# Row factors of five norms moved behind the linears, half-angle tanh gates, and the MLP's square on ScalarE

## The chip, the cores and the metric

The kernel runs on one core of a Trainium2 chip. A core has TensorE (matrix products into eight PSUM banks of 128 partitions x 512 float32), VectorE, ScalarE, GpSimd (POOL in the profile) and SyncE, which issues most of the loads. The engines run apart from each other, each through its own list of instructions, and meet in semaphores. The metric is the device time of one execution in microseconds, the median of several runs.

## The reference

Three transformer layers over x of 512 rows and 1024 columns. The first has dilated attention, a gated convolution, attention over a memory of 256 rows, and an MLP of width 2816 with a depthwise convolution of three taps. The other two, cut to what matters here:

```
def rmsnorm(x, g):
    xf = x.astype(jnp.float32)
    y = xf * lax.rsqrt(jnp.mean(xf * xf, axis=-1, keepdims=True) + RMS_EPS)
    return (y * g.astype(jnp.float32)).astype(x.dtype)

def hybrid_layer(x, ...):
    h = rmsnorm(x, norm_mix)
    proj = h @ w_in        # q_a, k_a, v_a, f_a, q_b, kv_b, g_b, gate_a, gate_b
    o_a = fox_attention(...)           # 8 heads, causal, with a forget gate
    o_c, o_s, o_w = nsa_attention(...) # compressed, selected, window; q_b and k with partial rotation
    mixed = sigmoid(gate_a) * (o_a @ w_o_fox) + sigmoid(gate_b) * (o_n @ w_o_nsa)
    x = x + mixed @ w_out
    h = rmsnorm(x, norm_mlp)
    return x + jnp.square(jax.nn.relu(h @ w_up)) @ w_down
```

There are eight norms over rows of x or of the memory: numbers 0 and 1 at the start, 2 ahead of the first MLP, 3 and 4 in the second layer, 5 and 6 in the third, 7 at the end.

## The kernel before

Everything is held transposed: x lies in SBUF as eight chunks of 128 columns by 512 rows of the sequence, so a row's factor differs along the free dimension. A weight matrix comes in blocks of 128 output columns by 1024 inputs. SyncE loads them into a ring of three slots (w_raw), GpSimd splits each into w_hi (rounded, L336) and w_lo (the rest, L339), and `linear` on TensorE multiplies: for each of eight chunks three matmuls of 512 columns, w_hi by hi, w_hi by lo and w_lo by hi (L386 to L388), which is 24 for a block, all into one bank. The input of a linear is likewise held as a rounded part and a rest, such as hn_hi and hn_lo. The semaphore blocks_done counts blocks that TensorE has finished; `filled(t)` is its value at which output tile t is complete, and `took(t)` the semaphore of the engine that empties its bank. Output tiles go round banks 0 to 3, but for the gates' tiles, which all use bank 3.

The order of the work on each engine is written out by hand, and nothing reorders it. Where a norm stands behind a residual add:

- `add_residual` on VectorE adds each of eight output tiles to x (L1152); ScalarE squares the chunk, VectorE adds up the squares (`norm_add`, L1010);
- TensorE makes row sums (`norm_mean`, L418), ScalarE the root (L773), VectorE the reciprocal (L1015), TensorE spreads it over 128 partitions into bank 7 (`norm_spread`, L427);
- VectorE multiplies each chunk of x by gain and factor (L1022), ScalarE rounds it to hn_hi (L778), VectorE takes the rest, hn_lo (L1027); then `linear_pair` starts, which works on two tiles chunk by chunk.

A layer's input projections (`ph["in"]`) are, in order: two tiles for the compressed branch (cmp), one with the forget and branch gates, four kz, then four groups, each a product with compression weights (w1, L401) and four tiles: cp, v, qr (query to be rotated), and kr, kr, v, v. In step i TensorE does the linear of tile i, and then the small product of tile i-1 into bank 5 for the rotation (`rotate`, L451), which waits until the rotation before it is complete; VectorE finishes the rotation of tile i-2 in its step i (L1348 to L1354).

`attend` runs units of 128 queries of one head, with 128 to 512 keys. In the last 64 of a layer's 96 units, TensorE puts two chunks of a gate tile's linear behind each unit, so that four units fill one of sixteen tiles. ScalarE takes each as exp(-x) into sg (L792), and VectorE adds one and takes the reciprocal in four quarters (L1101, L1103), a quarter ahead of each unit. Later the two branches' output products are multiplied with them (L1393 to L1398). In the second and third layer's MLP ScalarE takes max(x, 0) and its square, VectorE squares again in full precision and takes the rest (L984, L986, L1407, L1409).

## Time and profile before

| | |
|---|---|
| median of 3 runs | 2533.56 us |
| lowest and highest run | 2531.5 and 2534.91 us |
| the profiled execution, its own time as its span | 2533.8 us |
| TensorE matmuls, busy | 2388.3 us (94%) |
| GpSimd, busy | 1511.9 us (60%) |
| VectorE, busy | 1485.1 us (59%) |
| ScalarE, busy | 604.6 us (24%) |
| TensorE waiting in the second layer's projections for L1329 | 7.0 us, once |

The span stands for the profiled execution's own time; no other time is given for it. Busy shares are means over stages with different limits. A row in order of time gives start and duration in microseconds, the engine, the line of the kernel and what it writes and reads; the bracket at its end is how long the engine sat idle before it and what ended that. The ends of matmuls are modelled; their starts are what to read. The granted clock of TensorE is given as a share of its full 2.4 GHz, so 0.5 is its other level of 1.2 GHz.

### The profile page before, as it was taken

To read this page: it belongs to the slowest core of one execution; us is meant where nothing else is said; L and a number is where in the kernel's file an instruction comes from. 1 tells how busy PE (TensorE), PEld (TensorE's weight loads), DVE (VectorE), ACT (ScalarE), POOL (GpSimd) and SP (SyncE) were. 2 spreads that over 40 slices of the span, in tenths; PEclk is the share of its full clock that TensorE was granted. 3 is DMA by queue.
4 is the path that set the end of the run, shared out by engine and by line. 5 is a ranking of instruction groups with operands and counts; after the bars stand their busy time and mean duration, and the time that the engine had idled before them with its cause. 6 is when DMAs were issued, how large, how long until landed. Compare 5 with 4: busy or idle time off the path is not lost.

```text
span 2533.8 us, 31054 instructions
## 1 busy us (share of the span) xinstructions
PE 2388.3 (94%) x11580; PEld 1947.6 (77%) x11580; DVE 1485.1 (59%) x1955; ACT 604.6 (24%) x1305; POOL 1511.9 (60%) x677
## 2 busy tenths in 40 slices
PE   4996999999998999999999999989999999999998
PEld 3674778888876778888778888768788887788886
DVE  6798646675142246998586084340559985770742
ACT  2214612221012134342121021121253431210210
POOL 3670059888865631435778788655403347697884
PEclk9998999999989999999999999899899999999999
DMA  4220023323322310111223333223201112233322
GB/s 167 75 75 17 1 67 100 99 92 100 108 83 83 117 51 17 45 48 59 91 74 101 93 98 100 83 80 104 75 9 49 44 51 92 75 101 99 99 92 75
DMA packets 53695, 195.88 MB, mean 77 GB/s; under 512 B 5952, under 2 KB 5952, under 8 KB 53312
## 3 DMA queue, kind: packets, MB, share of 16 engines
q1 hardware_dynamic: 51408, 187.72, 23.2%
q10 hardware_dynamic: 2160, 6.37, 0.7%
q8 instruction: 92, 1.51, 0.3%
q14 instruction: 35, 0.29, 0.0%
HBM read 191.97 MB, written 2.10 MB: 77 GB/s over the span
## 4 chain that ended last, share of the span: by engine, by line
PE 70%; DVE 25%; issue 3%; ACT 2%; POOL 1%; DMA 0%; DVEq 0%; SPq 0%; POOLq 0%; ACTq 0%
PE bank L386 19%; PE bank L388 19%; PE bank L387 19%; DVE sg L1103 4%; PE bank L478 3%; DVE sg L1101 3%; PE bank L509 3%; DVE cols L1115 2%; DVE cols L1129 2%; DVE conv_acc L1044 2%; PE bank L489 1%; DVE on L1134 1%; DVE tmp L1396 1%; DVE cmp_g L1303 1%; PE bank L451 1%
## 5 line engine op out<-in xcount | busy, mean ns | idle before, releaser
L336 POOL TENSOR_TENSOR w_hi<-w_raw,zero 128x1024 fp32r<-128x1024 f32 x336 | 658.9, 1961 | 968.5 <-PE bank L388 944.4
L339 POOL TENSOR_TENSOR w_lo<-w_raw,w_hi 128x1024 fp32r<-128x1024 f32 x336 | 855.5, 2546 | 26.4
L386 PE MATMUL bank<-hn_hi,w_hi 128*128 128x512 f32 x1632 | 668.1, 409 | 22.1 <-DVE hn_lo L1027 14.3
L388 PE MATMUL bank<-hn_hi,w_lo 128*128 128x512 f32 x1632 | 644.4, 395 | 0.0
L387 PE MATMUL bank<-hn_lo,w_hi 128*128 128x512 f32 x1632 | 643.9, 395 | 0.0
L386 PEld LDWEIGHTS bank<-hn_hi,w_hi 128*128 128x128 f32 x1632 | 312.3, 191 | 92.5 <-issue 22.5
L388 PEld LDWEIGHTS bank<-hn_hi,w_lo 128*128 128x128 f32 x1632 | 310.9, 191 | 67.5
L387 PEld LDWEIGHTS bank<-hn_lo,w_hi 128*128 128x128 f32 x1632 | 312.3, 191 | 64.8 <-issue 5.1
L1152 DVE TENSOR_TENSOR x<-bank,x 128x512 f32<-128x512 f32 x64 | 44.2, 691 | 467.3 <-PE bank L388 467.3
L386 PE MATMUL bank<-hid_hi,w_hi 128*128 128x512 f32 x688 | 267.7, 389 | 0.0
L387 PE MATMUL bank<-hid_lo,w_hi 128*128 128x512 f32 x688 | 267.7, 389 | 0.0
L388 PE MATMUL bank<-hid_hi,w_lo 128*128 128x512 f32 x688 | 267.7, 389 | 0.0
L1409 DVE TENSOR_TENSOR hid_lo<-t,hid_hi 128x512 fp32r<-128x512 f32 x64 | 177.2, 2768 | 2.2
L1407 DVE TENSOR_TENSOR t<-tmp 128x512 f32<-128x512 f32 x64 | 127.8, 1997 | 50.0 <-ACT tmp L984 47.3
L387 PEld LDWEIGHTS bank<-hid_lo,w_hi 128*128 128x128 f32 x688 | 129.1, 188 | 26.9
L386 PEld LDWEIGHTS bank<-hid_hi,w_hi 128*128 128x128 f32 x688 | 129.1, 188 | 26.8
L388 PEld LDWEIGHTS bank<-hid_hi,w_lo 128*128 128x128 f32 x688 | 129.1, 188 | 26.7
L798 ACT ACTIVATE pT<-bank 128x128 f32<-128x128 f32 (+2 forms) x240 | 108.8, 453 | 161.2 <-PE bank L489 160.8
L805 ACT ACTIVATE prow<-bank,cols 128x128 f32<-128x128 f32 (+1 forms) x208 | 108.4, 521 | 153.7 <-DVE cols L1115 151.4
L984 ACT ACTIVATE tmp<-bank 128x512 f32<-128x512 f32 x64 | 38.3, 598 | 435.0 <-PE bank L388 435.0
L1115 DVE TENSOR_REDUCE cols<-bank 128x1 f32<-128x128 f32 (+1 forms) x208 | 100.8, 484 | 61.5 <-PE bank L482 51.1
L489 PE MATMUL bank<-fc,prow 128*128 128x128 f32 x640 | 112.1, 278 | 21.7 <-ACT prow L805 21.7
(270 smaller groups left out, 3173.2 us busy)
## 6 DMA issues: line engine op xcount, KB each, us to landing
w_raw<-wstream SPq DMA_DIRECT2D x352, 512.0 KB, 3.4
x<-xT SPq DMA_DIRECT2D x4, 512.0 KB, 9.7
out<-yout ACTq DMA_DIRECT2D x8, 256.0 KB, 2.2
mem_x<-memT SPq DMA_DIRECT2D x1, 1024.0 KB, 16.0
lnc<-lncount ACTq DMA_DIRECT2D x1, 1024.0 KB, 4.8
cs<-trig ACTq DMA_DIRECT2D x2, 512.0 KB, 3.3
par<-params ACTq DMA_DIRECT2D x1, 707.5 KB, 6.3
fc<-fconst ACTq DMA_DIRECT2D x1, 592.0 KB, 8.6
```

The costliest lines, as they stand in the source:

```text
L336: nc.gpsimd.tensor_tensor(w_hi[:, slot, :], w_raw[:, slot, :], zeros, ALU.add).then_inc(w_rounded, 1)
L339: nc.gpsimd.tensor_tensor(w_lo[:, slot, :], w_raw[:, slot, :], w_hi[:, slot, :].bitcast(f32), ALU.subtract).then_inc(w_split, 1)
L386: nc.tensor.matmul(ps[bank][:, 0:cols_], wh, a_h, start=c == 0, stop=False)
L387: nc.tensor.matmul(ps[bank][:, 0:cols_], wh, a_l, start=False, stop=False)
L388: mm = nc.tensor.matmul(ps[bank][:, 0:cols_], wl, a_h, start=False, stop=c == chunks - 1)
L489: mm = nc.tensor.transpose(ps[4 + j % 2 * 1][:, c * P:(c + 1) * P], prow[:, j % 3, c * P:(c + 1) * P], ident)
L798: A(pT[:, j % 3, 0:w], ps[4 + j % 2][:, 0:w], ACT.Copy).then_inc(p_kept, 1)
L805: A(prow[:, i % 3, 0:w], src, ACT.Exp, scale=-1.0, bias=cols[:, 0, i % 64:i % 64 + 1], accum_out=cols[:, 1, i % 64:i % 64 + 1]).then_inc(r ...
L1103: link(V.reciprocal(sg[:, g, part], sg[:, g, part]))
L1115: V.tensor_reduce(mn, ps[i % 3][:, 0:w], AX.X, ALU.min).then_inc(row_min, 1)
L1407: link(V.tensor_tensor(t1[:, :], tmp[:, n % 3, :], tmp[:, n % 3, :], ALU.mult))
L1409: V.tensor_tensor(hid_lo[:, i, :], t1[:, :], hid_hi[:, i, :].bitcast(f32), ALU.subtract).then_inc(ff_lo, 1)
```

## The change

The rows' factors of norms 2 to 6 are no longer multiplied into the linear's input. `norm_ahead` on ScalarE and the extended `add_residual` on VectorE split x times the gain into hn_hi and hn_lo chunk by chunk, as residual adds complete, and the linear starts with these. The means stand in the pair behind chunk 3 and the spread behind chunk 7; ScalarE copies the spread factors from bank 7 to `rs`, and then, in the layers, issues the load of the angles that stood behind the norm before. `scale(t)` on VectorE multiplies every output tile by `rs` in place in its bank, in all 44 tiles of the first MLP's up product, in all projections and in all gate tiles; in the other MLPs the factor is part of the instruction that takes max(x, 0), which goes from ScalarE to VectorE, and the square in full precision goes from VectorE to ScalarE. The gates are tanh(x/2) on ScalarE; VectorE's mixing adds one in the same instruction as it multiplies, and the half is in the rounding. The first MLP's loop has its products one pair of tiles later. The first layer's mix_hi and mix_lo lie elsewhere in SBUF, since hn_hi and hn_lo are now written while they are read.

```
@@ TAKER
-                 "fox": "dve", "nsa": "dve", "relu": "act"}
+                 "fox": "dve", "nsa": "dve", "relu": "dve"}
@@ linear_pair, TensorE
+                    if n is not None and c == 3:
+                        norm_mean(n)
+                if n is not None:
+                    norm_spread(n)
@@ new, ScalarE
+            def norm_ahead(n, ts_):
+                for c in range(DC):
+                    act.wait_ge(dve_took, tiles[ts_[c]][6])
+                    A(hn_hi[:, c, :], x[:, c, :], ACT.Identity, scale=pcol(NORM_G[n], c)).then_inc(norm_hi, 1)
+                    if c >= 2:
+                        act.wait_ge(norm_acc, (DC - 2) * n + max(c - 2, 1))
+                    else:
+                        act.wait_ge(norm_sum, n)
+                    A(sq[:, c % 2, :], x[:, c, :], ACT.Square).then_inc(norm_sq, 1)
+                act.wait_ge(norm_sum, n + 1)
+                A(rt[:, 0:TT], ps[7][:, 0:TT], ACT.Sqrt, bias=pcol("eps")).then_inc(norm_rt, 1)
+                act.wait_ge(norm_row, n + 1)
+                A(rs[:, :], ps[7][:, :], ACT.Copy).then_inc(rs_kept, 1)
@@ gates, ScalarE
-                        act.wait_ge(blocks_done, filled(t))
+                        act.wait_ge(rs_applied, SCALED[t])
...
-                        A(sg[:, g, :], ps[3][:, :], ACT.Exp, scale=-1.0).then_inc(act_took, 1)
+                        A(sg[:, g, :], ps[3][:, :], ACT.Tanh, scale=0.5).then_inc(act_took, 1)
@@ new, VectorE
+            def scale(t):
+                dve.wait_ge(blocks_done, filled(t))
+                bank = ps[tiles[t][4]]
+                V.tensor_tensor(bank[:, :], bank[:, :], rs[:, :], ALU.mult).then_inc(rs_applied, 1)
@@ attend, VectorE
-                    g = None if gates_from is None else (i - gates_from - 1) // 4 - 1
-                    if g is not None and 0 <= g < len(gate_tiles) - 1:
...
-                            link(V.tensor_scalar(sg[:, g, :], sg[:, g, :], 1.0, None, ALU.add))
-                        part = slice(quarter * P, (quarter + 1) * P)
-                        link(V.reciprocal(sg[:, g, part], sg[:, g, part]))
+                    if gates_from is not None and gates_from < i <= u1 and (i - gates_from) % 4 == 0:
+                        scale(gate_tiles[(i - gates_from) // 4 - 1])
@@ add_residual, VectorE
-                    if n is not None and m >= 2:
+                    if n is not None and 2 <= m < DC - 1:
+                        norm_add(n, m - 1)
+                    if n is not None and n < 7:
+                        dve.wait_ge(norm_hi, DC * n + m + 1)
+                        V.scalar_tensor_tensor(out=hn_lo[:, m, :], in0=x[:, m, :], scalar=pcol(NORM_G[n], m),
+                                               in1=hn_hi[:, m, :].bitcast(f32), op0=ALU.mult,
+                                               op1=ALU.subtract).then_inc(norm_lo, 1)
+                    if n is not None and m == DC - 1:
                         norm_add(n, m - 1)
@@ projections, VectorE
                 for i in range(len(jobs) + 2):
+                    if i < len(jobs) and tiles[jobs[i]][0] != "w1":
+                        scale(jobs[i])
@@ mixing, VectorE
-                    if m == 1:
-                        link(V.tensor_scalar(sg[:, 15, :], sg[:, 15, :], 1.0, None, ALU.add))
-                        link(V.reciprocal(sg[:, 15, :], sg[:, 15, :]))
...
-                    V.tensor_tensor(mx_lo[:, m, :], tmp[:, m % 3, :], mx_hi[:, m, :].bitcast(f32),
-                                    ALU.subtract).then_inc(mix_split, 1)
+                    V.scalar_tensor_tensor(out=mx_lo[:, m, :], in0=tmp[:, m % 3, :], scalar=0.5,
+                                           in1=mx_hi[:, m, :].bitcast(f32), op0=ALU.mult,
+                                           op1=ALU.subtract).then_inc(mix_split, 1)
@@ MLP of layers 2 and 3, VectorE
+                            V.scalar_tensor_tensor(out=tmp[:, n % 3, :], in0=ps[tiles[up[i]][4]][:, :], scalar=0.0,
+                                                   in1=rs[:, :], op0=ALU.max, op1=ALU.mult).then_inc(dve_took, 1)
```

The order on VectorE in a layer's projections, at the rotation of the query tiles. Before, each rotation is three instructions in a row: times cosine, rotated part times sine, sum into qb.

```order
L1348 TENSOR_TENSOR t_116<-tmp,cs_102 128x512 [waits roped,fg_parts,rotated]
L1349 TENSOR_TENSOR tmp<-bank,cs_102 128x512 [waits dve_chain]
L1351 TENSOR_TENSOR qb<-t_116,tmp 128x512 [waits dve_chain]
L1348 TENSOR_TENSOR t_116<-tmp,cs_102 128x512 [waits roped,fg_parts,rotated]
L1349 TENSOR_TENSOR tmp<-bank,cs_102 128x512 [waits dve_chain]
```

Changed, with L1049 the scaling of a tile in its bank (the first row holds those of the tiles from the third kz to the third qr):

```order
L1049 TENSOR_TENSOR bank<-bank,rs 128x512 [waits blocks_done] x13
L1396 TENSOR_TENSOR t_116<-tmp,cs_102 128x512 [waits roped,fg_parts,rotated]
L1397 TENSOR_TENSOR tmp<-bank,cs_102 128x512 [waits dve_chain]
L1399 TENSOR_TENSOR qb<-t_116,tmp 128x512 [waits dve_chain]
L1049 TENSOR_TENSOR bank<-bank,rs 128x512 [waits blocks_done]
L1396 TENSOR_TENSOR t_116<-tmp,cs_102 128x512 [waits roped,fg_parts,rotated]
```

The rotation of the first qr tile now stands behind the scaling of the third, and that of the second behind the scaling of the fourth.

The order on VectorE in `attend`, between two gate tiles. Before, a unit is the minimum of its scores (L1115), the reciprocal of a sum, a gate factor and the output (L1134), and the gate's quarter stands ahead of it.

```order
L1101 TENSOR_SCALAR sg<-sg 128x512 [waits act_took]
L1103 RECIPROCAL sg<-sg 128x128 [waits dve_chain]
L1115 TENSOR_REDUCE cols<-bank 128x1 [waits scored,dve_chain]
L1126 RECIPROCAL cols<-cols 128x1
L1129 TENSOR_TENSOR cols<-cols,gates 128x1 [waits dve_chain]
L1134 SCALAR_TENSOR_TENSOR on<-bank,cols,on 128x64 [waits pv_done,dve_chain]
L1103 RECIPROCAL sg<-sg 128x128
```

Changed, the same place, where L1146 is the minimum and L1165 the output:

```order
L1165 SCALAR_TENSOR_TENSOR on<-bank,cols,on 128x64 [waits pv_done,dve_chain]
L1049 TENSOR_TENSOR bank<-bank,rs 128x512 [waits blocks_done]
L1146 TENSOR_REDUCE cols<-bank 128x1 [waits scored]
L1157 RECIPROCAL cols<-cols 128x1
L1160 TENSOR_TENSOR cols<-cols,gates 128x1 [waits dve_chain]
```

Five instructions on sg for every four units give way to one on the bank, which stands between the tile's last matmul and ScalarE's reading of it.

## Rows read from the trace of the kernel before

**Rows 1.** The page: busy time by engine; then shares of the chain by line.
```profile
PE 2388.3 (94%) x11580; PEld 1947.6 (77%) x11580; DVE 1485.1 (59%) x1955; ACT 604.6 (24%) x1305; POOL 1511.9 (60%) x677
...
PE bank L386 19%; PE bank L388 19%; PE bank L387 19%; DVE sg L1103 4%; PE bank L478 3%; DVE sg L1101 3%; PE bank L509 3%; DVE cols L1115 2%; DVE cols L1129 2%; DVE conv_acc L1044 2%; PE bank L489 1%; DVE on L1134 1%; DVE tmp L1396 1%; DVE cmp_g L1303 1%; PE bank L451 1%
```

**Rows 2.** TensorE in order of time at norm 2: start, duration, instruction, idle before.
```profile
359.01 1.05 PE L418 MATMUL bank<-fc,t 128*128 128x1 f32 x8 [2.58 <-DVE t L1010]
...
361.53 2.07 PE L427 MATMUL bank<-fc,ri 128*128 128x128 f32 x8 [0.57 <-DVE ri L1015]
365.99 0.76 PE L386 MATMUL bank<-hn_hi,w_hi 128*128 128x512 f32 x1 [2.39 <-DVE hn_lo L1027]
```

**Rows 3.** VectorE and ScalarE, same view: last residual tile; later tiles of the first MLP.
```profile
356.47 0.69 DVE L1152 TENSOR_TENSOR x<-bank,x 128x512 f32<-128x512 f32 x1 [2.95 <-PE bank L388]
...
385.20 0.78 ACT L908 ACTIVATE yrow<-bank,par 128x512 f32<-128x512 f32 x1 [0.48 <-PE bank L388]
390.64 0.78 ACT L908 ACTIVATE yrow<-bank,par 128x512 f32<-128x512 f32 x1 [4.66 <-PE bank L388]
```

**Rows 4.** TensorE in order of time behind the mixing; busy times and granted clock by stretch.
```profile
1223.59 0.50 PE L386 MATMUL bank<-mx,w_hi 128*128 128x512 f32 x1 [2.02 <-DVE mx L1398]
...
1224.00:1228.00 4.00, 4.00 (x13) 3.08 (x12) 0.69 (x1) 0.63 (x1) 3.29 (x2) 0.60 0.13 50
```

**Rows 5.** Order of time at norm 3, VectorE and ScalarE's queue; the page's issues (KB, landing).
```profile
727.92 0.69 DVE L1152 TENSOR_TENSOR x<-bank,x 128x512 f32<-128x512 f32 x1 [12.22 <-PE bank L388]
...
746.16 0.33 ACTq L921 DMA_DIRECT2D cs<-trig  x1
...
755.31 4.24 DVE L1303 TENSOR_TENSOR cmp_g<-cmp_t,par 128x496 f32<-128x496 f32 x2
762.07 5.36 DVE L1303 TENSOR_TENSOR cmp_g<-cmp_t,par 128x496 f32<-128x496 f32 x2 [2.53 <-ACT cmp_t L953]
767.35 0.28 DVE L1310 COPY z<-bank 128x128 f32<-128x128 f32 x1
...
769.26 2.34 DVE L1312 SCALAR_TENSOR_TENSOR z<-z 128x32 f32<-128x32 f32 x1
...
cs<-trig ACTq DMA_DIRECT2D x2, 512.0 KB, 3.3
```

**Rows 6.** Order of time in attention, TensorE, VectorE and ScalarE, first and a later gate tile.
```profile
979.83 0.47 PE L386 MATMUL bank<-hn_hi,w_hi 128*128 128x512 f32 x1
...
991.22 0.50 PE L386 MATMUL bank<-hn_hi,w_hi 128*128 128x512 f32 x1
...
1048.31 0.50 PE L386 MATMUL bank<-hn_hi,w_hi 128*128 128x512 f32 x1
...
1059.73 0.50 PE L386 MATMUL bank<-hn_hi,w_hi 128*128 128x512 f32 x1
...
988.05 0.69 DVE L1115 TENSOR_REDUCE cols<-bank 128x1 f32<-128x512 f32 x1 [2.00 <-PE bank L482]
...
990.57 0.60 ACT L792 ACTIVATE sg<-bank 128x512 f32<-128x512 f32 x1 [1.01 <-PE bank L388]
```

**Rows 7.** Order of time at rotations and at the end of the projections, three engines.
```profile
863.28 2.40 DVE L1348 TENSOR_TENSOR t<-tmp,cs 128x512 f32<-128x512 f32 x1 [79.10 <-PE bank L451]
...
868.55 1.02 PE L451 MATMUL bank<-tmp,fc 128*128 128x512 f32 x2
...
907.43 0.60 ACT L940 ACTIVATE sq<-bank 128x512 f32<-128x512 f32 x1 [6.54 <-PE bank L388]
...
910.22 0.28 DVE L1360 TENSOR_SCALAR t<-bank,par 128x62 f32<-128x62 f32 x1 [3.74 <-PE bank L704]
```

**Rows 8.** Order of time in the first MLP, then groups by line (count, busy, mean ns).
```profile
504.93 1.89 POOL L336 TENSOR_TENSOR w_hi<-w_raw,zero 128x1024 fp32r<-128x1024 f32 x1 [1.07 <-PE bank L388]
...
505.18 2.19 DVE L1273 TENSOR_TENSOR hid_lo<-tmp,hid_hi 128x512 fp32r<-128x512 f32 x1 [0.77 <-ACT hid_hi L913]
...
L1044 DVE SCALAR_TENSOR_TENSOR conv_acc<-conv_in,par,conv_acc 128x512 f32<-128x512 f32 x60 | 59.2, 1028 | 0.0
```

More of the change, by code:

```diff
@@ L269, in build @@
         NORM_AFTER = {2: OUT1, 3: DN1, 4: LIN[0]["out"], 5: LIN[0]["down1"], 6: LIN[1]["out"], 7: LIN[1]["down1"]}
+        SCALED = {}
+        for t in UP1 + [t for ph in LIN for t in ph["in"] + ph["gates"] if tiles[t][0] != "w1"]:
+            SCALED[t] = len(SCALED) + 1
         NORM_G = {0: "mix_g", 1: "mem_g", 2: "ffn_g", 3: "norm_mix0", 4: "norm_mlp0", 5: "norm_mix1",
@@ L918, in _ @@
                 ph = LIN[l]
-                norm(3 + 2 * l, x, hn_hi)
-                act.wait_ge(blocks_done, B_L + l * LAYER_BLOCKS)
+                norm_ahead(3 + 2 * l, LIN[0]["down1"] if l else DN1)
                 act.dma_start(cs2[:, :, :], trig2).then_inc(trig2_loaded, 16)
@@ L974, in _ @@
                     act.wait_ge(mix_full, DC * l + m + 1)
-                    A(mx_hi[:, m, :], tmp[:, m % 3, :], ACT.Copy).then_inc(mix_rounded, 1)
-                norm(4 + 2 * l, x, hn_hi)
+                    A(mx_hi[:, m, :], tmp[:, m % 3, :], ACT.Copy, scale=0.5).then_inc(mix_rounded, 1)
+                norm_ahead(4 + 2 * l, ph["out"])
                 for half in range(2):
@@ L1256, in _ @@
             add_residual(OUT1, 2)
[L1257 to L1258 removed]
+            norm_inverse(2)
+            dve.wait_ge(rs_kept, 1)
+            for j in range(22 + 1):
                 for k in range(2):
[L1260 to L1274 removed]
@@ new lines, in _ @@
+                    if j < 22:
+                        scale(UP1[2 * j + k])
+                    p_ = j - 1
+                    if p_ >= 0 and k == 0:
+                        dve.wait_ge(*took(UP1[2 * p_ + 1]))
+                        dve.wait_ge(ff_silu, p_ + 1)
+                        V.tensor_tensor(tmp[:, p_ % 3, :], yrow[:, (2 * p_) % 4, :], yrow[:, (2 * p_ + 1) % 4, :],
+                                        ALU.mult).then_inc(ff_full, 1)
+                    if p_ >= 0 and k == 1:
+                        dve.wait_ge(ff_full, p_ + 1)
+                        dve.wait_ge(ff_hi, p_ + 1)
+                        V.tensor_tensor(hid1_lo[:, p_, :], tmp[:, p_ % 3, :], hid1_hi[:, p_, :].bitcast(f32),
+                                        ALU.subtract).then_inc(ff_lo, 1)
@@ L1280, in _ @@
                 ph = LIN[l]
-                norm(3 + 2 * l, x, hn_hi, hn_lo)
                 dve.wait_ge(blocks_done, B_L + l * LAYER_BLOCKS)
```

133 lines of the change are left out of this document (69 added, 64 removed).

## The prediction

> **What bounds the kernel now.** I read the page's busy shares first, then the chain of waits, then, at each place that the diff touches, the order in time of TensorE and of the engine that feeds it. TensorE is busy 94% of the span [rows 1], so a part of the change counts only by what it does to TensorE's gaps. The page's chain also shows L1101 and L1103, the gates' reciprocals, with 3% and 4% of the span. That invites a wrong reading, and it is checked below.
>
> One weight block of 24 matmuls takes TensorE 5.44 us: that is the distance between two tiles in the first linear behind a norm, 385.20 to 390.64 [rows 3]. I write F for the moment at which a tile's last matmul is done.
>
> **Part 1, norms 2, 4 and 6: a gain of 25.** Before, TensorE waits for the last residual add, does the means at 359.01, the spread at 361.53, and starts the linear only at 365.99 [rows 2]. From the last residual tile (F = 356.47) to the third tile of the next linear (385.20) are 28.73 us [rows 3]. In the changed kernel the pair starts at F, since seven of its eight chunks are split already. The same stretch then holds 3 x 5.44 = 16.32 of linear, 2.0 for the sixteen instructions of the means (two rows like the first of rows 2, 1.05 each) and half of the spread's 2.07, which before ran at half clock: 19.4. The means stand behind chunk 3, at F + 5.44, and want the last addition of squares. On VectorE that is now queued behind the new subtraction, and both meet GpSimd's weight splitting: a VectorE addition with both inputs in SBUF that starts at 505.18, while GpSimd is in its L336 (504.93 to 506.82), takes 2.19 us and ends 0.55 behind GpSimd's end [rows 8]; the residual add, which reads a bank, takes 0.69 [rows 3]. The new subtraction reads x and hn_hi, both in SBUF, and an instruction of its kind took 2.34 for 32 columns with GpSimd at work [rows 5] and 1.03 for 512 with GpSimd idle [rows 8]. Two such per block put GpSimd's two instructions and VectorE's two in single file, 1.89 + 0.55 + 2.3 + 0.9 = 5.6 against 5.44, so they fall behind by some 0.15 a block, 1 us at the end. So 20.4 instead of 28.7: 8.3 each, 25 for the three. Bounds: 6.5 (the wait cools TensorE's clock) and 9.3 each.
>
> [...]
>
> **Part 2, norms 3 and 5: a gain of 6.** Here TensorE is not what the stage waits for. F is 727.9; the chain goes over cmp_g at 755.31 and 762.07 to the gate columns at 767.35 [rows 5]. In the new kernel the pair is done at F + 12.9 with the means in it. ScalarE copies the spread row (0.60, as L792 in rows 6) at about F + 15, and only then issues the load of the angles, which before it issued at 746.16, hidden [rows 5]; it takes 3.3 to land. VectorE's first scaling waits for it: F + 18.6. Behind that come 0.7 of scaling, four copies at 0.6, 4.8 of cmp_g, and again 0.7 + 2.4 + 5.3, then two scalings and the copy and turn of the gate tile, 2.0: F + 36.5. Before it was 767.35 - 727.9 = 39.5. So 2.9 each; bounds 0 and 8 (the load lands at once, the contended rows don't).
>
> **Part 3, the mixing of the two branches: nothing.** The reciprocal of the last gate goes from VectorE. Before, TensorE waited 2.02 for the last mx_lo, and for the four microseconds from 1224 its mean granted clock was 0.60, that is four fifths of them at 1.2 GHz instead of 2.4 [rows 4]. But the new mx_lo subtraction is again of the slower kind, two SBUF inputs: by the same single file VectorE is about 1 us late at the last tile and finishes it at F + 6.6, where before it did so at F + 6.7. Zero taken, +4 and -1 for a layer as bounds.
>
> **Part 4, the gates.** The reading of the chain is refuted by one comparison. The first gate tile's period, from 979.83 to 991.22, has no reciprocal, and VectorE waits for TensorE in it (2.00 at 988.05); it is 11.39 long. A later one, 1048.31 to 1059.73, has all of them and is 11.42 [rows 6]. So TensorE sets the pace with or without them, and 32 x 0.03 = 1 us is what their removal gives. At the end of attention VectorE's backlog goes, 1 us a layer. Together 3; upper bound 8.
>
> What is added does count. All gate tiles use bank 3, and the next may start when ScalarE has read the last. Before: F, then 0.60 of ScalarE (990.57), and TensorE goes on at 991.22, just what its other work takes. Now F + 0.04, scaling 0.69, 0.04, tanh 0.60, 0.04: 1.41 against 0.69. That is 0.72 for each of 15 passages in two layers: a loss of 21.6. The scaling works in place in a bank, which no row shows; with one bank operand it is 0.69, with it cheaper or dearer by a tenth the loss is 19 to 25. The order shows no table load around the tanh.
>
> **Part 5, the rotations: the largest loss.** In the layer's input projections VectorE rotates q and k. TensorE's rotation of tile i-1 follows its linear of tile i and waits until VectorE has finished rotation i-2, as there is one bank for it. Before, VectorE did that during the linear, and the wait was nothing (at 868.55 no idle) [rows 7]. Now `scale` of tile i stands ahead of it on VectorE, and waits for F of that very linear. So VectorE begins when TensorE has finished, and TensorE waits for all of it: 0.73 of scaling, then multiply, multiply, add. The first pays 0.69 three times, as GpSimd idles there: 3.0. The second and the one in k are in contention, as the multiply of 2.40 at 863.28 was [rows 7]: by the single file of part 1 the first ends at F + 2.5, the last at F + 5.3: 5.4, and 5.4 for k above the 0.6 that it waited before. The last k rotation now comes behind the last v tile's scaling and holds up the compressed branch, which before had its turn at 910.22, F + 2.8 (ScalarE takes that tile at 907.43 [rows 7]): 3.0 more. Sum 16.8 a layer, 33.6 for two. Bounds 11 and 20 a layer.
>
> **Part 6, the clock.** The idle of 2.02 was followed by four microseconds at 0.60, which costs 4 x 0.4 = 1.6 [rows 4]. Three new idles of 3 to 5 us a layer, one of which takes the place of a smaller one of before: 2.5 x 1.6 = 4, for two layers 8, bounds 3 and 17.
>
> Hidden, as VectorE has room: 44 scalings of the first MLP (VectorE is needed 9.5 of 10.9 us there, and its contended products end with GpSimd's instruction, whenever they start), the squares on ScalarE.
>
> **Sum.** Span 2533.8, which is 0.2 above the median of the runs, so one serves as the other. 2533.8 - 25 - 5.8 - 3 + 21.6 + 33.6 + 8 = 2563.2. I say 2562.
>
> **Rivals.**
> *The norms win.* VectorE's order does no harm, because its scaling is early enough that the rotation of two tiles ago still fits before TensorE asks. Then parts 5 and 6 vanish: 2533.8 - 33.8 + 21.6 = 2521.6, faster. For it: VectorE was idle for 79 us ahead of the first rotation [rows 7]. Against it: the order puts scaling of tile i in front, and that can't run before F. It decides from the point where the four places cost under 6 us a layer. Chance 0.13.
> *The gates' small idles cool the clock.* 0.8 us of idle in 12. If each passage cost a stretch at 1.2 GHz, 30 x 1.6 = 48: 2610. For it: one idle of 2 us did. Against it: at this size nothing in the profile does. Chance 0.09.
> *The chain's shares are real.* 7% of the span is 180 us, 2380. Against it: rows 6. Chance 0.01.
> *The two sides cancel,* rotations at the lower and norms at the upper bound: 2533.8 - 28 - 10 - 8 + 20 + 22 + 3 = 2533. Chance 0.05.
> My forecast has 0.72. The range takes the forecast's own, 2540 to 2590, and goes down until the faster case is half in: 2526 to 2590. A change under 0.2%, 5 us, is what a measurement of this kernel can't tell from none. Faster 0.15, same 0.05, slower 0.80.
>
> **What would show it.** Right: TensorE goes from the last residual block into hn_hi with no gap; between it and the third tile about 20 us; gate periods of 12.1; TensorE waiting for qb and ksw three times a layer, 3 to 5.5 each; scaling at 0.69. Wrong: gate periods still 11.4, or rotations without a wait (then it is faster), or DOWN1's first tile waiting for hid1_lo (then VectorE has no room in the first MLP, and it is slower still).

## The result: 0.7% slower, and the profile of the changed kernel

Before, the median of four runs is 2532.62 us (2531.5 to 2534.91); the changed kernel takes 2552.39 (2548.01 to 2553.89). The ratio is 1.0072, with a 95% interval of 1.006 to 1.0084: slower by 18 us, where 28 were forecast. The profiled execution has a span of 2549.4 us against 2533.8, so 15.6 us are what the two traces can explain. The page of the changed kernel, busy times and the shares of the chain by line (they answer to [rows 1]):

```profile
PE 2383.1 (93%) x11580; PEld 1941.3 (76%) x11580; DVE 1238.5 (49%) x1883; ACT 605.3 (24%) x1310; POOL 1493.3 (59%) x677
...
PE bank L391 23%; PE bank L393 22%; PE bank L392 22%; PE bank L489 5%; PE bank L520 5%; PE bank L500 2%; DVE conv_acc L1081 2%; DVE bank L1049 1%; PE bank L462 1%; ACT sg L814 1%; DVE ri L1254 1%; PE bank L576 1%; DVE cmp_g L1351 1%; POOL w_lo L344 1%; DVE t L1038 1%
```

VectorE lost 247 us of busy time, and the two reciprocal lines with their 7% are gone from the chain. The kernel is slower all the same. Where the time went is told by TensorE's waits, a group a line: total, how often, the longest.

```profile
PE bank L391 <- ACT sg L814: 19.2, 30, 0.6
PE bank L455 <- ACT fgs L970: 17.2, 2, 8.7
PE bank L462 <- DVE qb L1399: 17.1, 4, 5.5
...
PE bank L462 <- DVE ksw L1402: 12.2, 2, 6.1
...
PE bank L724 <- DVE t L1408: 4.0, 2, 2.3
```

Before, no wait for sg was listed, and those of the rotations for qb and ksw were 2.2 and 0.6 in all. The wait for fgs, the gate tile's columns behind norms 3 and 5, is new too; but there TensorE no longer waits for lf, 14.0 in two before, nor for the norm's steps, and the stretch as a whole is shorter, as the table says. The stages can be cut exactly, because the residual additions on VectorE stand at known places; from the first to the last of DOWN1's (the residual additions behind the first MLP), for one, are 104.72 us in both traces. This is the account, in us, the changed kernel minus the one before:

| stretch | layer 2 | layer 3 | forecast |
|---|---|---|---|
| norm 2, from the last addition of OUT1 to the first of DOWN1 (266.73, now 257.28) | -9.45 | | -8.3 |
| norms 4 and 6, same kind of stretch (110.36, now 100.89) | -9.47 | -9.42 | -8.3 each |
| norms 3 and 5, from the last residual addition to the first rotation | -7.9 | -9.5 | -2.9 each |
| first rotation to the compressed branch's rotation | +24.3 | +24.3 | +20.8 each |
| from there to the first turn of oa, near the attention's end | +10.2 | +10.2 | +10.3 each |
| from there to the first residual addition | -3.8 | -1.4 | -1 each |
| residual additions behind it (39.68, now 38.09) | -1.6 | 0 | 0 |

With -1.0 at the two ends of the program this gives +15.6, as the spans do.

**Norms 2, 4 and 6.** TensorE in order of time in the changed kernel, then VectorE, then TensorE's busy time and granted clock (the last but two numbers are clock and DMA share) in the stretch. These answer to [rows 2, 3].

```profile
361.37 1.05 PE L425 MATMUL bank<-fc,t 128*128 128x1 f32 x8
...
368.75 1.05 PE L434 MATMUL bank<-fc,ri 128*128 128x128 f32 x8
369.55 0.48 PE L391 MATMUL bank<-hn_hi,w_hi 128*128 128x512 f32 x1
```

```profile
356.03 0.69 DVE L1183 TENSOR_TENSOR x<-bank,x 128x512 f32<-128x512 f32 x1 [0.15 <-PE bank L393]
357.51 1.00 DVE L1188 SCALAR_TENSOR_TENSOR hn_lo<-x,par,hn_hi 128x512 fp32r<-128x512 f32 x1 [0.79 <-ACT hn_hi L791]
358.44 2.88 DVE L1038 TENSOR_TENSOR t<-t,sq 128x512 f32<-128x512 f32 x1
```

```profile
356.00:372.00 16.00, 16.00 (x83) 1.00 0.21 67
```

No bracket stands on any of TensorE's rows: the pair starts at F, the last addition of squares ends at 361.32, and the means start at 361.37 without a gap. The spread takes 1.05 and not 2.07.

**Norm 3.** ScalarE's queue and VectorE, answering to [rows 5]; the first is the issue of the angles' load.

```profile
733.67 0.34 ACTq L946 DMA_DIRECT2D cs<-trig  x1
```

```profile
737.05 0.70 DVE L1049 TENSOR_TENSOR bank<-bank,rs 128x512 f32<-128x512 f32 x1 [5.59 <-DMA cs<-trig]
...
753.94 0.29 DVE L1358 COPY z<-bank 128x128 f32<-128x128 f32 x1 [0.84 <-PE bank L455]
...
754.53 0.19 DVE L1360 SCALAR_TENSOR_TENSOR z<-z 128x32 f32<-128x32 f32 x1
```

Here F is 718.03. The first scaling starts at F + 19.0 and waits for the load, the gate columns are copied at F + 35.9. That they were at F + 39.5 before is in [rows 5], and so is the 2.34 that the smallest of them took beside GpSimd; now it takes 0.19.

**The gates.** Two starts of a gate tile on TensorE, answering to [rows 6]:

```profile
1034.08 0.50 PE L391 MATMUL bank<-hn_hi,w_hi 128*128 128x512 f32 x1 [0.64 <-ACT sg L814]
...
1046.24 0.50 PE L391 MATMUL bank<-hn_hi,w_hi 128*128 128x512 f32 x1 [0.64 <-ACT sg L814]
```

The period is 12.16 and was 11.42. TensorE's busy time and clock in the layer's attention:

```profile
924.00:1180.00 256.00, 245.99 (x1487) 0.99 0.10 32
```

**The rotations.** TensorE's rotations of layer 2 (L462) with their idle before, the compressed branch's (L724), then VectorE ahead of the third of them; [rows 7] are the same places before.

```profile
844.45 1.02 PE L462 MATMUL bank<-tmp,fc 128*128 128x512 f32 x2
853.99 1.10 PE L462 MATMUL bank<-tmp,fc 128*128 128x512 f32 x2 [3.06 <-DVE qb L1399]
866.06 2.05 PE L462 MATMUL bank<-tmp,fc 128*128 128x512 f32 x2 [5.49 <-DVE qb L1399]
867.90 6.93 PE L406 MATMUL bank<-cmp_g,w_raw 128*128 128x62 f32 x32
...
901.76 2.05 PE L462 MATMUL bank<-tmp,fc 128*128 128x512 f32 x2 [6.11 <-DVE ksw L1402]
...
917.11 0.69 PE L724 MATMUL bank<-t,fc 128*128 128x62 f32 x2 [2.34 <-DVE t L1408]
```

```profile
860.61 0.70 DVE L1049 TENSOR_TENSOR bank<-bank,rs 128x512 f32<-128x512 f32 x1 [6.77 <-PE bank L393]
861.22 1.95 DVE L1396 TENSOR_TENSOR t<-tmp,cs 128x512 f32<-128x512 f32 x1
...
863.93 1.99 DVE L1399 TENSOR_TENSOR qb<-t,tmp 128x512 f32<-128x512 f32 x1
```

VectorE is idle for 6.77 us, until TensorE's linear is done; then it scales the new tile, and only behind that rotates the old one, while TensorE waits. The same stretch before, on TensorE:

```profile
862.22 1.02 PE L451 MATMUL bank<-tmp,fc 128*128 128x512 f32 x2
...
880.53 2.04 PE L451 MATMUL bank<-tmp,fc 128*128 128x512 f32 x2 [1.11 <-DVE qb L1351]
...
910.61 0.43 PE L716 MATMUL bank<-t,fc 128*128 128x62 f32 x2
```

That is 48.4 us, and now 72.7. The new waits make up 15.3 of the 24.3 (3.06 + 5.49 + 6.11 + 2.34 against 1.11 + 0.57). The other 9 are clock; three stretches of the changed kernel:

```profile
864.00:868.00 4.00, 1.94 (x3) 0.74 0.00 0
868.00:872.00 4.00, 4.00 (x21) 0.50 0.00 0
872.00:876.00 4.00, 4.00 (x17) 0.50 0.45 135
```

A granted clock of 0.50 is the lower of TensorE's two levels, 1.2 GHz. It comes behind the idle of 5.49 and stays for some thirteen microseconds, to about 879; L406, 3.68 at the full clock, takes 6.93 there. Behind the idle of 3.06 the clock stayed at 1.00 (856 to 860), behind that of 6.11 it was at 0.50 to about 907. That the 9 are clock is a reckoning so far; experiment 2 tests it.

### The profile page after: what moved, and what is told of

Its sections match the earlier page's. It is cut to its first block, busy times and chain, and to the rows that moved or that the text cites. A ratio compares the mean times of both kernels' runs of the same rounds, so it can differ in the third digit from the quotient of the medians.

```text
span 2549.4 us, 30724 instructions
## 1 busy us (share of the span) xinstructions
PE 2383.1 (93%) x11580; PEld 1941.3 (76%) x11580; DVE 1238.5 (49%) x1883; ACT 605.3 (24%) x1310; POOL 1493.3 (59%) x677
## 4 chain that ended last, share of the span: by engine, by line
PE 85%; DVE 10%; ACT 2%; issue 1%; POOL 1%; DMA 1%; DVEq 0%; SPq 0%; POOLq 0%; ACTq 0%
PE bank L391 23%; PE bank L393 22%; PE bank L392 22%; PE bank L489 5%; PE bank L520 5%; PE bank L500 2%; DVE conv_acc L1081 2%; DVE bank L1049 1%; PE bank L462 1%; ACT sg L814 1%; DVE ri L1254 1%; PE bank L576 1%; DVE cmp_g L1351 1%; POOL w_lo L344 1%; DVE t L1038 1%
## 5 line engine op out<-in xcount | busy, mean ns | idle before, releaser
L341 POOL TENSOR_TENSOR w_hi<-w_raw,zero 128x1024 fp32r<-128x1024 f32 x336 | 647.2, 1926 | 1003.2 <-PE bank L393 962.5
L1049 DVE TENSOR_TENSOR bank<-bank,rs 128x512 f32<-128x512 f32 x122 | 84.5, 694 | 276.6 <-PE bank L393 259.4
L1146 DVE TENSOR_REDUCE cols<-bank 128x1 f32<-128x128 f32 (+1 forms) x208 | 100.4, 483 | 205.7 <-PE bank L493 199.3
L1459 DVE SCALAR_TENSOR_TENSOR tmp<-bank,rs 128x512 f32<-128x512 f32 x64 | 44.1, 691 | 198.4 <-PE bank L393 185.1
L1012 ACT ACTIVATE sq<-tmp 128x512 f32<-128x512 f32 x64 | 40.4, 632 | 420.7 <-DVE tmp L1459 420.7
L500 PEld LDWEIGHTS bank<-fc,prow 128*128 128x128 f32 x640 | 73.6, 144 | 66.7 <-issue 34.5
```

The source lines that it names most:

```text
L341: nc.gpsimd.tensor_tensor(w_hi[:, slot, :], w_raw[:, slot, :], zeros, ALU.add).then_inc(w_rounded, 1)
L500: mm = nc.tensor.transpose(ps[4 + j % 2 * 1][:, c * P:(c + 1) * P], prow[:, j % 3, c * P:(c + 1) * P], ident)
L1049: V.tensor_tensor(bank[:, :], bank[:, :], rs[:, :], ALU.mult).then_inc(rs_applied, 1)
L1146: V.tensor_reduce(mn, ps[i % 3][:, 0:w], AX.X, ALU.min).then_inc(row_min, 1)
```

## The experiments

Stages are cut as in the table above. Times are medians; ratios are to the kernel before, run on the same chip.

**1. The rotation ahead of the next scaling.** VectorE's loop over the projections:

```
 for i in range(len(jobs) + 2):
+    if 0 <= i - 2 < len(jobs) and tiles[jobs[i - 2]][0] in ("qr", "kr"):
+        ...                              # the rotation, unchanged
     if i < len(jobs) and tiles[jobs[i]][0] != "w1":
         scale(jobs[i])
...
-    if 0 <= i - 2 < len(jobs) and tiles[jobs[i - 2]][0] in ("qr", "kr"):
-        ...
```

> The changed kernel with one block moved on VectorE: in the layers' input projections the rotation of tile i-2 (multiply, multiply, add) stands ahead of the scaling of tile i instead of behind it. Theory (part 5 of the prediction): the scaling in front, which waits for the last matmul of tile i, is what keeps TensorE waiting for qb and ksw (17.1 and 12.2 us in the changed kernel's trace, 2.2 and 4.4 of the same kind before), and the 1.2 GHz stretches behind these waits come from them. From the second rotation to the compressed branch's rotation are 63.1 us in the changed kernel and 42.1 before, so the stretch should fall back to 42 to 43, 42 us over both layers: about 2510 us, 0.984 of the changed kernel, and below the kernel before. Rival: the waits come from the scalings' load on VectorE as such and from single file with GpSimd, whatever the order; then at least half of the waits stays and the time is above 2535.

Measured: 2509.16, ratio 0.9905 (0.989 to 0.9919), 43 us below the changed kernel. TensorE's rotations in this kernel:

```profile
850.87 1.02 PE L462 MATMUL bank<-tmp,fc 128*128 128x512 f32 x2
...
862.85 2.05 PE L462 MATMUL bank<-tmp,fc 128*128 128x512 f32 x2 [1.12 <-DVE qb L1349]
```

The two layers' stretches from the last residual addition of one stage to the first of the next fall by 22.7 and 21.3. The rival is out: VectorE does the same scalings and the same contended multiplications, and only their order differs.

**2. The clock behind the rotations' idle.** In the changed kernel, matmuls that nobody reads fill TensorE's wait; first 12 in front of each of the three waiting rotations.

```
 pe.wait_ge(*took(t))
+if idx_of[0] % 6 in (1, 2, 5):
+    for _ in range(12):
+        nc.tensor.matmul(ps[7][:, :], identb, bc[:, 0:S], start=True, stop=True)
 rotate(roped_n, tmp[:, roped_n % 2, :])
```

> The changed kernel with 12 idle-time matmuls (bf16, 512 columns, into the bank of the norms, read by nobody) in front of each of the three rotations a layer that wait for VectorE (idle 3.06, 5.49 and 6.11 us). 12 of them take about 2.6 us at the full clock, so they end inside the waits. Theory (part 6): the idle cools the clock; with less of it the stretches at 1.2 GHz behind the waits (866 to 878 us and 902 to 906 us in the changed kernel) get shorter, and the time falls by 3 to 6 us a layer, about 2543. Rival: the clock falls whatever TensorE does there, or only a smaller part of the wait than 2.6 decides: no change, within 2 us, and the loss of 21 us a layer is the waits alone.

Measured: 2549.29, ratio 1.0061 (1.0048 to 1.0075). That is not told apart from the changed kernel (1.006 to 1.0084), so the theory, 3 to 6 us a layer, missed. The idle before the third rotation of layer 2 was still 2.79, and behind it the clock was 0.50 as before:

```profile
872.00:876.00 4.00, 4.00 (x20) 0.50 0.00 0
```

This row is of an execution of 2558.25 us, the longest of the five by 8, with a mean clock of 0.968 where the other four have 0.974 and the changed kernel 0.970 to 0.972. It shows that the clock can fall behind 2.79, not that it did in the other four. Next the wait was filled altogether, with 14, 25 and 28 matmuls.

> As the changed kernel with the idle-time matmuls in front of the three waiting rotations, but 14, 25 and 28 of them, so that nearly no idle is left there (12 each left 0.36, 2.79 and 3.42 us, and the granted clock behind the second and third was 0.50 all the same). Theory (part 6): the remaining idle of about 3 us was what cooled the clock, so with none left the stretches at 0.50 behind the rotations go, and the time falls by 3 to 5 us a layer, to 2543 to 2546. Rival: the fall of the clock has nothing to do with the idle in front of the rotations: the clock rows stay as they are, time 2549 to 2555.

Measured: 2535.22, ratio 1.0009 (0.9998 to 1.002): 17 us faster than the changed kernel, for matmuls that compute nothing. The idle rows have gone from the first three rotations, and so has the low clock behind them:

```profile
868.00:872.00 4.00, 4.00 (x34) 1.00 0.29 82
872.00:876.00 4.00, 4.00 (x18) 1.00 0.82 293
```

The stages fall by 8.6 and 7.5, which is what was left above the waits (9 a layer). The waits of VectorE are all still there; so of the 24.3 a layer, some 16 are waiting and some 8 the clock. The mechanism of part 6, that these idles bring the low clock, is shown, and its size was half of what it should be.

**3. The load of the angles, early.**

```
 A(hn_hi[:, c, :], x[:, c, :], ACT.Identity, ...).then_inc(norm_hi, 1)
+if c == DC - 1 and n in (3, 5):
+    act.dma_start(cs2[:, :, :], trig2).then_inc(trig2_loaded, 16)
...
 norm_ahead(3 + 2 * l, ...)
-act.dma_start(cs2[:, :, :], trig2).then_inc(trig2_loaded, 16)
```

> The changed kernel with one DMA moved: ScalarE issues the load of the angles right behind the eighth rounding of norms 3 and 5, no longer behind the whole norm. Theory (part 2): VectorE's first scaling waits for this load until F + 19.0; with the load early it waits only for ScalarE's copy of the factor row, near F + 15.5, and what follows (cmp_g, gate columns, first turn) is a chain that moves with it: 3.3 us earlier in each of two layers, about 6.5 in all, 2546 us. Rival: the chain to the gate columns is bound by single file with GpSimd on cmp_g, and the start of the first scaling is absorbed: no change, within 1 us.

Measured: 2552.82, ratio 1.0077 (1.0064 to 1.009). Two rows of VectorE, with F at 720.48:

```profile
736.81 0.70 DVE L1050 TENSOR_TENSOR bank<-bank,rs 128x512 f32<-128x512 f32 x1 [2.88 <-ACT rs L802]
...
754.11 0.29 DVE L1359 COPY z<-bank 128x128 f32<-128x128 f32 x1 [0.84 <-PE bank L455]
```

The mechanism works: the first scaling is at F + 16.3 and the gate columns at F + 33.6, sooner by 2.7 and 2.3. The time doesn't follow: at the stages' end the two layers are +0.3 and -1.0. What was won had gone long before the rotations: the compressed branch's second product (L406) starts at F + 82.9 in layer 2, and at F + 82.7 in the changed kernel; in layer 3 both have F + 81.6. In between TensorE waits 1.10 for a weight block, in this kernel as in the changed one. Here it runs slow behind it (0.64 over the four microseconds from 778.48), and there it does not (1.00). The first matmul behind the wait, here and then in the changed kernel:

```profile
780.12 0.77 PE L391 MATMUL bank<-hn_hi,w_hi 128*128 128x512 f32 x1 [1.10 <-POOL w_lo L344]
```

```profile
778.90 0.47 PE L391 MATMUL bank<-hn_hi,w_hi 128*128 128x512 f32 x1 [1.10 <-POOL w_lo L344]
```

Then, from the second to the third rotation of layer 2, are 13.7 us that were 12.1, with the same waits: behind the idle of 3.06 the clock was 0.62 for four microseconds here and 1.00 there. In layer 3 it is 12.1 in both. Why the clock falls behind a wait in one kernel and not behind the same wait in the other stays open. In the kernels of experiment 7 it is no different: with it 2477.44, without it 2480.32, ratios 0.9786 and 0.9785.

**4. The gate tiles dealt 3, 2, 3, 0.** TensorE's chunks in the attention; VectorE's scaling and ScalarE's tanh go one unit earlier.

```
-n = 2 * (i - gates_from)
+n = i - gates_from
...
-linear(gate_tiles[n // 8], hn_hi, hn_lo, S, DC, part=(n % 8, n % 8 + 2))
+if n % 4 < 3:
+    linear(gate_tiles[n // 4], hn_hi, hn_lo, S, DC, part=((0, 3), (3, 5), (5, DC))[n % 4])
```

> The changed kernel with the eight chunks of a gate tile dealt 3, 2, 3, 0 over the four attention units of a period instead of 2, 2, 2, 2, so that two units' attention work (about 3 us) lies between the last matmul of a gate tile and the first of the next, in place of one short unit's (about 0.95). Scaling and tanh follow one unit earlier. Theory (part 4): the passage over bank 3 costs TensorE 0.64 idle (0.72 predicted) 30 times and nothing else, so the period falls from 12.16 to 11.45 and the time by 19 to 21 us: about 2532. Rival: the period is set by the softmax chain over three engines, which the uneven filling makes wait (TensorE waiting for prow): nothing gained, or slower, 2552 to 2570.

Measured: 2522.22, ratio 0.9956 (0.9941 to 0.997), 30 us below the changed kernel, where 19 to 21 were expected. Starts of two gate tiles, no idle before them:

```profile
1042.23 0.48 PE L391 MATMUL bank<-hn_hi,w_hi 128*128 128x512 f32 x1
...
1053.52 0.48 PE L391 MATMUL bank<-hn_hi,w_hi 128*128 128x512 f32 x1
```

The period is 11.29, so 0.87 less than in the changed kernel and 0.13 less than before. Most of the 0.13 is a small wait at bank 3 that the kernel before had as well, too short for a bracket: the last matmuls of attention ahead of a gate tile (two of 64 columns) start 0.24 before it there (1048.07 and 1048.31) and 0.14 before it here (1042.09 and 1042.23). 15 x 0.87 = 13 a layer; the stages fall by 13.8 and 14.4.

**5. What a gate costs otherwise.** First the scaling of the gate tiles left out of the changed kernel (ScalarE waits for the linear and reads it unscaled).

```
-if gates_from is not None and gates_from < i <= u1 and (i - gates_from) % 4 == 0:
-    scale(gate_tiles[(i - gates_from) // 4 - 1])
```

> The changed kernel without the scaling of the gate tiles: ScalarE's tanh reads the bank as TensorE left it (the row factor is missing in the gates; all else is as in the changed kernel). Theory (part 4): the passage over bank 3 falls by the scaling and its semaphore, 0.735 in each period, from 12.155 back to 11.42, 22 us over 30 passages: 2530. Rival: the period is longer because of the tanh or of VectorE's order, not the scaling's place: period stays near 12.15, or falls by less than 0.4.

Measured: 2529.69, ratio 0.9994 (0.9984 to 1.0004), 23 below the changed kernel, periods of 11.42, as expected. All of the loss in the gates comes from the scaling between linear and tanh; the tanh and the rest of VectorE's order cost nothing there. Then the kernel before, without its reciprocals:

```
...
-    link(V.tensor_scalar(sg[:, g, :], sg[:, g, :], 1.0, None, ALU.add))
-part = slice(quarter * P, (quarter + 1) * P)
-link(V.reciprocal(sg[:, g, part], sg[:, g, part]))
...                                      # and the same two for the last gate, in the mixing
```

> The kernel before with the additions and reciprocals of all gates left out (the gates stay exponentials, so what the mixing multiplies with is another number; nothing else is left out). Theory (part 4): TensorE sets the period of 11.42 us with or without them, so they are worth 1 us in the periods and about 1 a layer at the end of the attention, 3 in all: 2530 us, period 11.39 to 11.42. Rival: the 7% of the chain that stand at the reciprocals' lines are real, 180 us, or at least a part that shows: under 2510.

Measured: 2527.18, ratio 0.9976 (0.9967 to 0.9986). The periods are 11.42, so the chain's 7% were no time. But the 4 to 6 us that it gives are more than the forecast's 3, and they are at the attention's end. TensorE's turns of on there, first in the kernel before, then without the reciprocals:

```profile
1169.26 3.62 PE L456 MATMUL bank<-fc,on 128*128 128x128 f32 x16
```

```profile
1169.95 1.97 PE L456 MATMUL bank<-fc,on 128*128 128x128 f32 x16 [0.83 <-DVE on L1126]
```

Sixteen transposes took 3.62 at the lower clock and 1.97 at the full one (in layer 3 of the kernel before 2.42). Before, TensorE waited 1.13 for VectorE at 1166.71 and then ran slow; without the reciprocals it waits 0.83 and 0.42 there and stays fast. The idle ahead of the mix is 0.6 instead of the 2.02 of [rows 4], as the last gate's reciprocal stood in its way. The first of the two is no sure effect of the reciprocals: the changed kernel has none, waits 1.13 at the same place in both layers, and its sixteen transposes take 1.97 in layer 2 and 2.38 in layer 3.

**6. The means in front again.** The changed kernel with norms 2 to 6 as they were ordered on TensorE before, the factor still applied behind the linears.

```
+norm(2)
-linear_pair(UP1[0], UP1[1], (norm_lo, 2 * DC), 2)
+linear_pair(UP1[0], UP1[1], (norm_lo, 2 * DC))
...                                      # norms 3 to 6 alike
```

> The changed kernel with the means and the spread of norms 2 to 6 put back ahead of the first pair of linears on TensorE; the factor is still applied behind the linears. It parts the two things that the change does to a norm: the inputs need no factor, and the norm's matmuls stand inside the pair. Theory (part 1): nearly all of the gain of 9.4 each in norms 2, 4 and 6 is the idle and half-clock time around the norm's matmuls, which come back when they stand in front: 6 to 9 us each, 3 x 7.5 = 22 slower, about 2575; norms 3 and 5 lose under 3 each since their stage hangs on VectorE. Rival: the gain comes from the scaled inputs' instructions being gone (VectorE's product and subtraction per chunk), whatever TensorE's order: then at most 3 us each, 2552 to 2561.

Measured: 2605.06, ratio 1.0285 (1.027 to 1.03): 53 slower than the changed kernel, where 22 were expected. TensorE at norm 2, and VectorE:

```profile
363.48 1.87 PE L425 MATMUL bank<-fc,t 128*128 128x1 f32 x8 [5.32 <-DVE t L1041]
...
367.62 2.08 PE L434 MATMUL bank<-fc,ri 128*128 128x128 f32 x8 [0.57 <-DVE ri L1046]
```

```profile
360.61 2.82 DVE L1041 TENSOR_TENSOR t<-t,sq 128x512 f32<-128x512 f32 x1
```

Norm 2 costs 10.3 more and norms 4 and 6 cost 9.4 more each, which is all that they had gained. So the gain is TensorE's order, and taking the factor out of the inputs only makes that order possible. What it takes off VectorE is given back: before, TensorE waited 2.58 for the addition of squares [rows 2] and here 5.32, as the new subtraction stands ahead of it. In norms 3 and 5 the stages grow by 10.7 and 10.4, not by the 3 at most that I expected: TensorE waits a further 4.33 for the reciprocal, which stands behind VectorE's memsets, and the gate columns come later by that. Next, hn_lo and the mix's low part are made from one SBUF tensor each instead of two (the subtraction of the high part is left out, so that they are not the rest any more):

```
-V.scalar_tensor_tensor(out=hn_lo[:, m, :], in0=x[:, m, :], scalar=pcol(NORM_G[n], m),
-                       in1=hn_hi[:, m, :].bitcast(f32), op0=ALU.mult, op1=ALU.subtract)
+V.tensor_scalar(hn_lo[:, m, :], x[:, m, :], pcol(NORM_G[n], m), None, ALU.mult)
...                                      # the mix's low part alike
```

> The kernel with the means ahead of the pair, and with the low parts of the norm's input and of the mix made from one SBUF input (a product with the gain or with 0.5; the subtraction of the high part is left out, so both low parts are wrong numbers). Theory (single file of VectorE's two-input instructions and GpSimd): behind the last residual tile of a norm stood 5.32 idle of TensorE, of which 2.9 was the contended last hn_lo of the tile before and the addition of squares behind it; with one input hn_lo takes 0.6 to 0.7 and the means start 2 to 3 us earlier in each of five norms: 10 to 15 us less than with the means in front alone (2605), about 2592. Rival: the wait is for the addition of squares, which is two-input itself and starts when GpSimd lets it: within 3 us of 2605.

Measured: 2601.35, ratio 1.0274 (1.0259 to 1.029), not told apart from 1.0285. VectorE there:

```profile
353.19 2.61 DVE L1191 TENSOR_SCALAR hn_lo<-x,par 128x512 fp32r<-128x512 f32 x1
...
357.70 0.74 DVE L1191 TENSOR_SCALAR hn_lo<-x,par 128x512 fp32r<-128x512 f32 x1 [0.79 <-ACT hn_hi L794]
358.36 2.82 DVE L1041 TENSOR_TENSOR t<-t,sq 128x512 f32<-128x512 f32 x1
```

Of the 10 to 15 us that were expected at most 4 came, about what the rival says. TensorE's wait is 5.06 (5.32 before this edit). But the edit did not do what it was made for: the form with one SBUF tensor is held up too, 2.61 at 353.19, where the expectation counted on 0.6 to 0.7 (see the last section). The last addition starts 2.14 behind the residual tile instead of 2.41 and takes 2.82 both times. What a low part that GpSimd can't hold up would give is not shown.

**7. The mends together.** Experiments 1 and 4:

> The two mends together on the changed kernel: VectorE's rotation ahead of the next scaling, and the gate tiles' chunks dealt 3, 2, 3, 0. Theory: both act in stages of their own and add up: -43 (measured alone) and -30 (measured alone), so about 2479 us, 0.979 of the kernel before. Rival: the earlier end of the projections shifts the weight splitting against the attention, and they share part of what they gain: 2490 or more.

Measured: 2480.32, ratio 0.9785 (0.9768 to 0.9802). The sum, 2479, holds. With the early load as well:

> As the kernel with the two mends, and also with the load of the angles issued behind the eighth rounding. Alone the early load brought the gate columns forward from F + 35.9 to F + 33.6 and changed nothing at the layer's end: the later rotation stretch ran longer at 1.2 GHz and gave it back. Theory: without the waits in the rotations there is nothing that gives it back, and 1 to 2 us a layer stay: about 2476. Rival: it is given back again, to TensorE's wait for GpSimd's weights behind the gate columns: 2479, no difference from the two mends alone.

Measured: 2477.44, ratio 0.9786 (0.9772 to 0.9799): no difference that this can tell. Last, on top of it, VectorE's order in front of the projections:

```
-if i < len(jobs) and tiles[jobs[i]][0] != "w1":
+if i == 0:
+    scale(jobs[0])
+    scale(jobs[1])
+elif i == 1:
+    scale(jobs[2])
+elif 2 < i < len(jobs) and tiles[jobs[i]][0] != "w1":
     scale(jobs[i])
...
-if i < len(jobs) and tiles[jobs[i]][0] == "cmp":
+if i in (0, 5):                          # behind the rest of the turn
```

> The kernel with the two mends and the early load, and VectorE's order in front of the layer's projections changed: the scalings of the second compressed tile and of the gate tile go ahead of the first cmp_g addition, and the second cmp_g addition (4.5 us beside GpSimd) goes behind the rotation work of the sixth tile. Theory: TensorE waits for the gate tile's read (8.7 us at F + 25 in the changed kernel, 6.4 with the early load) because the scaling of that tile stands on VectorE behind 4.5 us of cmp_g; read near F + 27 in place of F + 33.6 it gives 4 to 6 us a layer: about 2467 against 2477. Rival: ScalarE reads the gate tile behind the second compressed tile, which itself waits for cmp_g 0, and the additions moved behind collide with the splitting later: under 3 us in all.

Measured: 2474.15, ratio 0.9766 (0.9749 to 0.9783), 2.3% below the kernel before. In the traces the two layers are shorter by 3.3 and 3.5 than in the kernel without it, where 4 to 6 each were expected and under 3 in all by the rival; the runs' intervals overlap, so the times alone don't show a gain. TensorE at the gate tile's turn and at the sums behind it:

```profile
750.14 0.43 PE L455 MATMUL bank<-fc,fgs 32*128 32x32 f32 x4 [0.91 <-ACT fgs L972]
759.60 4.44 PE L705 MATMUL bank<-fc,lf 128*8 128x512 f32 x8 [3.39 <-DVE lf L1388]
```

The wait for fgs fell from 6.4 to 0.9. Part of it came back as a wait of 3.39 for lf, and L705 ran at the lower clock behind it.

## Why the prediction was right, and where its sizes were off

**Part 5 named the loss.** Four waits a layer were forecast at 3.0, 5.4, 6.0 (with the 0.6 of before) and 3.0. They are 3.06, 5.49, 6.11 and 2.34, at the places named, for the reason named: experiment 1 takes them away with the order alone. The rival in which the norms win is out, since the scaling of tile i did not run before F.

**Part 6 had the mechanism at half its size.** Forecast 4 a layer, measured 8 to 9. The term took one low stretch of 1.6 for each idle, from one row of [rows 4]. That price is not a steady one: in layer 3 of the kernel before the same wait, 2.01, is followed by a clock of 1.00. In the changed kernel there was none behind the idle of 3.06, but behind that of 5.49 the stretch was some thirteen microseconds long, and the compressed branch's rotation takes 0.69 where it took 0.43, so it was slow there too.

**Part 4** is right to 0.03: period 12.16 against 12.1, and each passage's loss 0.735 against 0.72. Its other half was mis-sized. The reciprocals' removal was put at 3 and is worth 4 to 6 (experiment 5). In the changed kernel the stretch behind the attention's pace gives -3.8, -1.4 and -1.6 (in the table), where -1 a layer was forecast. In layer 3 the -1.4 is the mix alone, and there **part 3**'s zero falls: the new mx_lo is slower, as said (2.10 against 1.93), but TensorE waits 0.6 for it where it waited 2.0. In layer 2 the same 1.4 is in the -3.8. The rest of it is the clock at the turns, which fell in one kernel and not in the other behind the same idle of 1.13, and the -1.6 is the low stretch of [rows 4], which is gone; what decides about the clock there stays open. I had VectorE's single file cost as much as the missing reciprocal gave; it did not.

**Part 1** gives 9.4 each for 8.3, just above its upper bound. The subtracted microsecond of single file is not seen: the additions end just as TensorE asks. The reason given was incomplete in one thing that experiment 6 shows: the whole gain is where the norm's matmuls stand.

**Part 2** is the largest error, 17.4 for 5.8; layer 3's 9.5 is above the bound of 8. The walk from F to the gate columns was good (F + 36.5 forecast, though its own terms add up to 36.9; F + 35.9 measured). The step that failed is to stop there. Of layer 2's 7.9, 3.5 are in front of the columns, 2.1 between them and the sums over the gate tile (F + 48.5 before, F + 42.8 now), and 2.1 are the sums' own time. Behind the columns VectorE's small operations no longer meet GpSimd (0.19 in place of the 2.34 in [rows 5]), and the sums run at the full clock: the next row is the one of before, then of the changed kernel.

```profile
776.41 4.43 PE L696 MATMUL bank<-fc,lf 128*8 128x512 f32 x8 [7.03 <-DVE lf L1329]
```

```profile
760.86 2.32 PE L704 MATMUL bank<-fc,lf 128*8 128x512 f32 x8
```

In all, the losses came out at 69 (63 forecast) and the gains at 53 (34 forecast), so the sum was 2563 where the trace has 2549. The two errors, 6 and 19, partly cancel; so much of the closeness is luck. The sign is not: for it to turn, the gains would have had to exceed 69.

The cooled clock of the gates' small idles, the second rival, is out: 30 idles of 0.64 left the mean clock at 0.99 there, and experiment 5 gives back 23 us for them, which is 30 x 0.735 and no more.

## What to carry to other kernels

When an operation is put in front of another engine's queue, ask what that engine was doing while the input was being made: here VectorE had 5 us of work that nobody waited for, and one new instruction in front of it, that waits for the linear's end, made all of it late. Moving the work behind by a few lines was worth 43 us, twice the loss. A short fixed chain between two uses of a bank can be hidden by dealing the filling work unevenly, so that the longest of the other work stands in the gap.

Waits of TensorE like these are to be counted with the low clock behind them. For the four of a layer, 17 us in all, it was half as much again as the 15 or 16 that they added; but it did not come behind each of them, so such a price is good for a sum of waits and not for a single one.

## What the runs showed of the hardware

- TensorE's clock: in the changed kernel's layer 2 it fell to 0.50 behind idles of 5.49 (for some thirteen microseconds) and 6.11 (for some six), and behind idles of 0.64, one in 12.2, the mean stayed at 0.99. In between, the same idle was followed by either level: 3.06 by 1.00 in the changed kernel and by 0.62 over four microseconds in experiment 3; 1.10 by 1.00 and by 0.64 in the same two; 2.02 by 0.60 in layer 2 of the kernel before, and 2.01 by 1.00 in its layer 3. With 2.79 of idle left of the 5.49 it fell in the one execution that was profiled; with none it did not. Matmuls that nobody reads, put into a wait that stays as long as it was, gave 17 us of 2552 back.
- A scaling in place in a bank by a row tile, 128x512, takes 0.694 (mean of 122), as much as with another output.
- VectorE's tensor_scalar with one SBUF tensor and a column of gains took 2.61 at 353.19 (experiment 6), beside GpSimd's subtraction:

```profile
352.80 2.72 POOL L344 TENSOR_TENSOR w_lo<-w_raw,w_hi 128x1024 fp32r<-128x1024 f32 x1
```

It ends 0.28 behind GpSimd's instruction. The one of 0.74 at 357.70 does so too: GpSimd's rounding, from 356.27, takes 1.89. The column of gains is not the reason: in the kernel before, the gates' addition of one (L1101, one SBUF tensor and a constant) took 2.49 at 992.76 and ended 0.29 behind GpSimd's instruction, and the 88 products of a bank with a column of par, added to yrow in SBUF (L1263, L1265), took 0.74 or 0.75 each, some of them beside GpSimd (511.92, with GpSimd's rounding from 510.37 to 512.26). The Trainium skill (SBUF — State Buffer, Who interferes with whom) names tensor_scalar among the instructions that can use both of VectorE's port pairs when their operands allow it, and can then contend with GpSimd, although they have one tensor input only. The trace agrees with that.
